# A table of places for some 110 steps of the attention stage

## The edit

The plan gets a table from step to place. Where a step stands in the table, it is put after the half-item that the table names; all other steps stay where the rules of the plan put them. The instructions of each step stay as they are. Against the rules, most entries differ by one or two half-items, a few by three or four, to either side: for example ("sk", 0) goes from 6 to 7 and ("kturn", 1) from 6 to 5, ("weigh", 3, 0) from 43 to 41, ("turn", 3, 0, 0) from 46 to 44, ("sv", 3) from 72 to 69, ("kturn", 17) to ("kturn", 19) from 37, 39, 41 to 40, 42, 44, ("exp", 5, 0) from 67 to 69, ("value", 3, 0) from 51 to 53, ("do", 0, 0) from 92 to 90.

```diff
--- before.py
+++ after.py
@@ -64,6 +64,30 @@
 
 PROMPT_AT = [(12, 23, 20), (22, 33, 31), (30, 44, 42), (40, 51, 48), (54, 68, 66), (64, 80, 78), (75, 92, 90), (86, 95, 94)]
 
+PLACE = {
+    ("dk", 0): 39, ("dk", 1): 41, ("dk", 2): 43, ("dk", 4): 47, ("dnew",): 85, ("do", 0, 0): 90, ("do", 0, 1): 90,
+    ("do", 1, 0): 92, ("dsum",): 86, ("dv", 0): 89, ("even", 4, 0): 56, ("even", 4, 1): 56, ("even", 5, 0): 69,
+    ("even", 5, 1): 70, ("even", 6, 0): 78, ("exp", 4, 0): 55, ("exp", 4, 1): 55, ("exp", 5, 0): 69, ("exp", 5, 1): 70,
+    ("exp", 6, 0): 79, ("exp", 6, 1): 81, ("exp", 7, 0): 90, ("exp", 7, 1): 91, ("factors",): 45, ("kturn", 1): 5,
+    ("kturn", 2): 8, ("kturn", 3): 10, ("kturn", 4): 10, ("kturn", 6): 16, ("kturn", 9): 20, ("kturn", 12): 25,
+    ("kturn", 13): 30, ("kturn", 14): 30, ("kturn", 15): 34, ("kturn", 16): 36, ("kturn", 17): 40, ("kturn", 18): 42,
+    ("kturn", 19): 44, ("kturn", 20): 44, ("pick", 0): 7, ("score", 0, 0): 11, ("score", 1, 1): 23,
+    ("score", 3, 0): 39, ("score", 3, 1): 41, ("score", 4, 1): 55, ("score", 5, 0): 63, ("score", 5, 1): 64,
+    ("score", 6, 0): 73, ("sk", 0): 7, ("sk", 1): 9, ("sk", 7): 21, ("sk", 9): 22, ("sk", 10): 25, ("sk", 12): 31,
+    ("sk", 13): 31, ("so", 0, 0): 49, ("so", 1, 0): 56, ("so", 1, 1): 61, ("so", 1, 2): 62, ("so", 1, 3): 66,
+    ("so", 2, 1): 69, ("so", 2, 2): 70, ("so", 3, 0): 75, ("so", 3, 1): 76, ("so", 3, 2): 78, ("so_new", SB): 80,
+    ("spread", DIL): 37, ("squares", SB): 89, ("sv", 0): 47, ("sv", 1): 55, ("sv", 2): 63, ("sv", 3): 69,
+    ("turn", 0, 0, 0): 19, ("turn", 0, 0, 1): 20, ("turn", 0, 1, 0): 21, ("turn", 0, 1, 1): 22, ("turn", 3, 0, 0): 44,
+    ("turn", 3, 0, 1): 45, ("turn", 3, 1, 0): 46, ("turn", 3, 1, 1): 47, ("turn", 4, 0, 0): 58, ("turn", 4, 0, 1): 59,
+    ("turn", 4, 1, 0): 61, ("turn", 4, 1, 1): 62, ("turn", 5, 0, 0): 71, ("turn", 5, 0, 1): 72, ("turn", 5, 1, 0): 74,
+    ("turn", 5, 1, 1): 75, ("turn", 6, 1, 0): 84, ("turn", 6, 1, 1): 85, ("value", 2, 0): 43, ("value", 2, 1): 43,
+    ("value", 3, 0): 53, ("value", 3, 1): 53, ("value", 4, 0): 69, ("value", 4, 1): 69, ("vturn", 2, 0): 41,
+    ("vturn", 2, 1): 42, ("vturn", 2, 2): 43, ("vturn", 3, 0): 51, ("vturn", 3, 1): 52, ("vturn", 3, 2): 53,
+    ("vturn", 4, 0): 67, ("vturn", 4, 1): 68, ("vturn", 4, 2): 69, ("weigh", 1, 1): 26, ("weigh", 2, 0): 32,
+    ("weigh", 2, 1): 33, ("weigh", 3, 0): 41, ("weigh", 3, 1): 44, ("weigh", 4, 0): 55, ("weigh", 5, 0): 67,
+    ("weigh", 6, 0): 78,
+}
+
 
 class Plan:
 
@@ -89,7 +113,7 @@
         after = {m: [] for m in range(120)}
 
         def put(m, *step):
-            after[m].append(step)
+            after[PLACE.get(step, m)].append(step)
 
         for j in range(PAIRS):
             for pp, k in ((j, SB), (PAIRS + j, DIL)):
```

## The program it belongs to

```python
qa, ka, va, qb, kb, vb = split(rmsnorm(x, g_attn) @ w_in)          # 1024 -> 6 x 512
z = qa @ ka.T * d**-0.5 + sb_bias                                  # stick-breaking
log_1m = where(mask, log_sigmoid(-z), 0)
o_a = where(mask, exp(log_sigmoid(z) + cumsum_from_right(log_1m) - log_1m), 0) @ va
o_b = combine(softmax(qb @ kb.T * d**-0.5 + rel_bias) @ vb         # windows (128,1) (512,4) (2048,16)
              for each window, by its denominators)
x = x + concat(rmsnorm(o_a), rmsnorm(o_b)) @ w_out
x = x + square(relu(rmsnorm(x) @ w_up)) @ w_down
y = rmsnorm(x, g_final)
```

## Where the time went without the edit

| what | us |
|---|---|
| time, median of 3 (lowest, highest) | 515.54 (513.62, 516.7) |
| the profiled execution's own time | 513.88 |
| span of its slowest core (core 3; the cores 503.8 to 512.3) | 512.3 |
| TensorE matmul busy | 463.2 (90%) |
| VectorE busy | 196.0 (38%) |
| ScalarE busy | 137.3 (27%) |
| GpSimd busy | 81.7 (16%) |

### Profiler output for the unedited kernel

How to read it: one execution, slowest core, us unless ns; L and a number is a source line. 1 busy time by engine, 2 the same in 40 slices (tenths; PEclk the granted TensorE clock), 3 DMA queues, 4 the chain that set the end, 5 groups by cost and what they waited for, 6 DMA issues and landing times. The chain is left out here.

```text
span 512.3 us, 11274 instructions; the slowest of 8 cores (503.8 to 512.3 us)
## 1 busy us (share of the span) xinstructions
PE 463.2 (90%) x4262; PEld 420.4 (82%) x4262; DVE 196.0 (38%) x366; ACT 137.3 (27%) x278; POOL 81.7 (16%) x71
## 2 busy tenths in 40 slices
PE   4884997998787998999999999998699999999994
PEld 4884787978677888888889888797599999999994
DVE  3697548427529517224152252530222222200002
ACT  5661542324060351303223132242231000000010
POOL 1022225133201222213331310100011000000000
PEclk9997998899898898999999999999799999999998
DMA  8954354736452551643967454003999999998001
GB/s 240 310 205 122 98 185 130 209 103 213 134 164 76 219 169 43 172 145 111 247 188 200 162 169 131 0 9 87 313 327 351 335 343 341 348 349 297 1 0 45
DMA packets 26925, 93.39 MB, mean 182 GB/s; under 512 B 7062, under 2 KB 10262, under 8 KB 21975
## 3 DMA queue, kind: packets, MB, share of 16 engines
q1 hardware_dynamic: 21514, 75.03, 45.5%
q0 software_dynamic: 4672, 17.35, 11.1%
q10 hardware_dynamic: 688, 0.30, 0.2%
HBM read 90.86 MB, written 10.16 MB: 197 GB/s over the span
## 5 line engine op out<-in xcount | busy, mean ns | idle before, releaser
L617 PE MATMUL both_acc<-pr_x_parts,pr_w_hi 128*128 128x344 f32 x768 | 195.8, 341 | 9.5 <-DVE at_VT L1257 6.0
L617 PEld LDWEIGHTS both_acc<-pr_x_parts,pr_w_hi 128*128 128x128 f32 x768 | 135.5, 197 | 18.4 <-issue 16.5
L617 PE MATMUL both_acc<-pr_x_parts,pr_w_lo 128*128 128x344 f32 x384 | 125.0, 329 | 0.0
L617 PEld LDWEIGHTS both_acc<-pr_x_parts,pr_w_lo 128*128 128x128 f32 x384 | 75.2, 196 | 0.0
L525 POOL TENSOR_TENSOR pr_w_lo<-pr_w_raw,pr_w_hi 128x1024 fp32r<-128x1024 f32 x14 | 33.5, 2393 | 100.8 <-ACT pr_w_hi L946 100.8
L1004 ACT ACTIVATE at_wT<-at_turned 128x512 f32<-128x512 f32 x32 | 19.1, 598 | 93.2 <-PE at_turned L669 93.2
L539 POOL DMA_INDIRECT at_ring<-in_cache_sb_k,pr_k_rows x16 | 21.6, 1350 | 75.0 <-DVE at_kT L1305 50.0
L1257 DVE TENSOR_TENSOR at_VT<-both_acc,pr_root 128x344 f32<-128x344 f32 x24 | 12.3, 513 | 47.4 <-PE both_acc L617 35.0
L1646 POOL TENSOR_TENSOR de_square<-de_square 128x136 f32<-128x136 f32 x7 | 3.3, 470 | 163.0 <-ACT de_square L1672 100.8
L1672 ACT ACTIVATE de_square<-de_x 128x136 f32<-128x136 f32 x6 | 1.6, 308 | 95.2 <-DVE de_x L1688 95.2
L1305 DVE STREAM_TRANSPOSE at_kT<-at_ring 128x1024 f32<-128x1024 f32 x21 | 25.9, 1235 | 3.0 <-DMA at_ring<-in_cache_sb_k,pr_k_rows 3.0
(11 more groups left out here) (217 smaller groups left out, 645.2 us busy)
## 6 DMA issues: line engine op xcount, KB each, us to landing
de_w<-in_w_rest SPq DMA_DIRECT2D x36, 1024.0 KB, 15.8
pr_w_raw<-in_w_in SPq DMA_DIRECT2D x20, 512.0 KB
at_stay<-by_distance SPq DMA_DIRECT2D x8, 512.0 KB, 6.9
out<-in_win_k SPq DMA_DIRECT2D x8, 510.0 KB, 7.0
out<-in_win_v SPq DMA_DIRECT2D x8, 510.0 KB, 6.7
fi_x<-in_x_groups SPq DMA_DIRECT2D x8, 344.0 KB, 15.1
qu_w_query<-in_w_in SPq DMA_DIRECT2D x4, 512.0 KB, 10.2
at_ring<-in_win_k SPq DMA_DIRECT2D x4, 512.0 KB, 4.8
```

The lines of the kernel that those rows point to most:

```text
L617: last = pe.matmul(acc[:, i % 2, 0:BANK], w[:, kc, :], x[:, kc, cols], start=(kc == 0 and part == 0), stop=(kc == KC - 1 and part == 2))
```

## Forecast, written ahead of the run

The prediction took TensorE to bound attention, so only its idle time or low-clock time could be won. Gains of 1.9 and 3.5 us sum to 5.4, from 515.5 to about 510; it predicted 510.5 us, range 503 to 516.

## On the chip

The kernel now needs 1.1% less time.

With the table the kernel took 510.84 us (median of 15 executions, 508.23 to 518.06), the kernel before 516.87 us in the same comparison (15 executions). The ratio is 0.9887 with a 95% interval of 0.9854 to 0.992, some 5.8 us. In the profiled executions the slowest core took 509.5 us against 512.3, and the mean of the eight cores fell from 508.9 to 502.4 us.

What follows compares the result with a forecast made beforehand.

Steps and rivals of the forecast that it cites:

- the terms of the sum: Attention: 1.9 us at the first score of cached keys plus 3.5 us from other waits, 5.4 us in all.
- TensorE bounds attention: Attention stage: TensorE busy 463.2 of 512.3 us; reordering can win only its idle time or time lost to low clock.
- the first score of cached keys, put one half-item later: Before the first cached-key score: 12 matmuls run inside the 7.21 us wait, gaining 1.9 us; some 5.3 us stay.
- a sixth of 21.7 us: TensorE's idle time from 78 to 234 and 312 to 364 us: the table removes about a sixth, 3.5 us.
- The evictions that the forecast named as the longest waits: TensorE's waits in attention for VectorE's evictions, in line behind other vector work; the longest 3.4 and 2.1 us.
- the clock doesn't change: TensorE's clock in attention, 0.87 in some stretches: no change of it was counted in the gain.
- the way to end slower: Key transposes 17 to 19 later, ring slots free later, TensorE waits more: 519 us; slower by over 0.5%: 0.14.

Runs made afterwards that it cites:

- the middle part alone: Kernel before plus only the 34 table entries whose steps stood after half-items 24 to 47: 541.45 us against 541.72 for the kernel before.
- the late part alone: Kernel before plus only the 64 table entries whose steps stood after half-item 48 or later: 540.41 us against 541.72 for the kernel before.

## Looking back

### Why the forecast time was right, and which of its steps was not

The forecast was 510.5 us in a range of 503 to 516, against a kernel before at 515.5; the measured ratio of 0.9887 is a gain of some 5.8 us, where 5.0 were forecast (the terms of the sum give 5.4). The main cause of the gain is idle time of TensorE that the table takes away in the second and later parts of attention. The projection's matmuls run as 96 half-items of 12, in the same order in every kernel, and serve as milestones; all times between them are means of the eight cores. From half-item 24 to the last, TensorE's idle time fell from 16.5 to 8.7 us and the time lost at 1.2 GHz from 4.0 to 2.5, together 9.3 us; the first 24 half-items gave 3.0 us of it back. With only the 34 entries that move steps between half-items 24 and 48, idle time and low clock there were 11.1 us in place of 15.8, and the later waits stayed; with only the 64 entries behind them, the idle time from half-item 48 on was 0.0 us in place of 4.7, but new waits came between half-items 44 and 48, where the two groups meet.

- **That TensorE bounds attention, and that only its idle time and its low clock can be won: right.** Matmul work up to the last half-item is the same within 0.3 us before and after, and the whole difference is idle time and clock.
- **That the first score of cached keys, put one half-item later, wins 1.9 us: wrong, and the sign too.** The step took one wait out of its surroundings and held the rest fixed. The wait of 6.5 us (mean of the cores) did shrink to 1.1, but in its place came 1.1 us for squares, 3.1 for the position table's one-hot input and 1.1 before the second score: 6.4 us. TensorE was at the low clock for 15.8 us up to half-item 24 in place of 12.8, which cost 2.3 us more. From VectorE's first transpose of the cached keys to half-item 12 it took 20.3 to 20.7 us in each of five kernels with the old order of the early steps, 24.8 with the whole table and 25.7 with the 15 early entries alone. Those entries alone made the time from the first half-item to the last 6.9 us longer than before, a part of it by keys that chanced to land later, and with all entries but those it was 318.6 us in place of 321.6.
- **That the rest wins about a sixth of 21.7 us, 3.5 us: mis-sized.** From half-item 24 to the last it won 7.8 us of idle time, out of 16.5 that stood there (the 21.7 us, of one core, also hold waits ahead of and behind these half-items). The sixth itself was worked out from no row. Many of these waits come from a step of TensorE put one or two half-items behind the step of another engine that feeds it, or from a transfer that starts only when TensorE has freed its slot shortly before, and distance covers such a wait entirely. Six entries alone, for three such waits, took idle time from half-item 48 on from 4.7 to 1.2 us; the whole table left 0.0. The evictions that the forecast named as the longest waits were not what gave way: 4.7 us before and 5.2 after, between half-items 24 and 48.
- **That the clock doesn't change: wrong in both directions.** It cost 2.3 us more up to half-item 24 and 1.5 less behind it. The rows show the first: 0.70 from 52 to 78 us on the slowest core of after and 1.00 on that of before (means of the cores 0.84 and 0.97). On every core of before a stretch of 6.8 to 10.2 us at 1.2 GHz stands around the wait for the first keys, and between half-items 48 and 95 of the new order, where TensorE has no idle time, the clock is 1.00 on every core. The Trainium skill, in "TensorE: Matmul & The Clock Gate", section "What's actually happening", says that "the default state is throttled, and activity releases the throttle." The traces agree in these two places; but between half-items 48 and 95 of before, with waits of at most 1.8 us each, 4.7 us in all, the clock was 1.00 on every core too, so not every wait costs clock.
- **That later key transposes would bring new waits, each like the 3.4 us of the longest eviction (the way to end slower): it happened, at 1.1 us in all.** Two scores of cached keys, near half-item 44, now wait 0.8 and 0.3 us for their keys.

So it was luck that the total came out close: an expected gain that was a loss and an estimate that was less than half of the truth cancelled. What stays open is which of the 15 early entries costs the 3 us. With the position table's first matmuls put back to their old place the time up to half-item 12 was 46.4 us in place of 46.5, as a wait for an eviction of keys took the place of that for the one-hot table; counted from the first transpose of keys, which came 1.2 us later there, it was 23.5 in place of 24.8, within the spread of the cores. Kept whole, the old order of these steps is better; why its one long wait does less harm was only seen, in less time at 1.2 GHz up to half-item 24 (10.7 us without the early entries, 15.8 with them), and not taken apart further.

### What to carry to other kernels

Where one engine is busy nearly all of the time and every step has a place between its items, list that engine's waits with the step that released each; where the releaser is a short step just ahead, one to three more items between the two can remove the wait whole, and so can freeing a buffer earlier where the releaser is a transfer that starts when its buffer comes free. A handful of such moves can be half of what a table of a hundred brings: here six of 113 entries brought 3.0 of 5.9 us. Where the releaser is a transfer whose landing the order does not move, or an engine that is itself busy there, moving the waiting step only moved the wait here, and the new order with several short waits had more time at the low clock than the old one with one long wait. Compare reordered kernels at milestones that both pass in the same order, on all cores, not in fixed windows.

### What the runs showed of the hardware that I had not expected

In many executions of the experiments the granted clock was, behind attention, neither of the two levels seen so far. The stretch from 390 to 500 us, of the kernel with the middle part alone, core 3:

```profile
390.00:500.00 110.00, 110.00 (x790) 110.00 (x790) 15.93 (x35) 2.62 (x9) 1.42 (x3) 0.81 0.73 255
```

and of the kernel before, core 3:

```profile
390.00:500.00 110.00, 110.00 (x952) 110.00 (x951) 16.66 (x37) 4.34 (x15) 2.36 (x5) 1.00 0.74 257
```

TensorE is busy for all of the 110 us in both, and starts 790 matmuls in place of 952, a ratio of 0.83. The kernel before, run beside it, took 541.72 us in place of 516.87. In the profiled executions that show this level it begins between 369 and 391 us, behind attention, and lasts nearly to the end; attention was not touched, not even where TensorE had no idle time: with all entries but that of the position table, every core ran half-items 48 to 95 at 1.00 and was at 0.81 from 376 us or earlier. With the late part alone, cores 0 and 2, which lie on one die, differ in the same stretch:

```profile
390.00:500.00 110.00, 107.59 (x927) 107.22 (x926) 14.60 (x33) 4.96 (x17) 2.36 (x5) 1.00 0.69 237
390.00:500.00 110.00, 110.00 (x790) 110.00 (x790) 13.71 (x32) 2.24 (x8) 1.41 (x3) 0.81 0.68 231
```

The Trainium skill, in "TensorE: Matmul & The Clock Gate", section "Seeing it yourself", tells of a peak-current limiter that takes a whole die to 13/16 of the clock once three of its cores run dense matmuls. The 0.81 of these rows agrees with 13/16. But the kernel before ran at 1.00 on all eight cores in its row's stretch, and with the late part alone cores 0 and 1 stayed at 1.00 while cores 2 and 3 of the same die were at 0.81, so here it is neither met every time nor by a whole die.
